# Moving splits, waits and buffers between engines in a one-core transformer layer: nine weight splits to GpSimd, a four-slot ring for the output weights, residual adds without a wait

**Trace summary.** One profiled execution on the slowest core, in us unless ns is written; L12 is line 12 of the kernel. 1 busy time (PEld: TensorE's weight loads), 2 busy tenths in 40 slices (PEclk: granted clock), 3 DMA queues, 4 the chain that ended last, 5 costly groups with the idle time before them and its releaser, 6 DMA issues.

```text
span 1419.9 us, 20517 instructions
## 1 busy us (share of the span) xinstructions
PE 1371.5 (97%) x7548; PEld 1232.9 (87%) x7548; DVE 806.2 (57%) x1201; ACT 701.2 (49%) x1409; POOL 434.2 (31%) x533
## 2 busy tenths in 40 slices
PE   7999989999999899999999999999999999999996
PEld 2899878999888878899998889999999999999995
DVE  4777677787768655245554456544435565344444
ACT  4867578787777633243333443433334443333332
POOL 3366648888878444440000001200000030000002
PEclk9999999999999999999999999999999999999998
DMA  9431101111111150164344333433333334333321
GB/s 347 144 99 53 35 25 43 42 43 28 35 38 38 55 221 1 60 236 148 148 162 149 119 119 119 165 141 122 118 126 126 127 126 162 125 139 119 118 89 45
DMA packets 50493, 154.63 MB, mean 109 GB/s; under 512 B 9848, under 2 KB 12440, under 8 KB 50424
## 3 DMA queue, kind: packets, MB, share of 16 engines
q1 hardware_dynamic: 49560, 150.60, 29.9%
q0 software_dynamic: 864, 3.15, 0.5%
HBM read 148.73 MB, written 4.83 MB: 108 GB/s over the span
## 4 chain that ended last, share of the span: by engine, by line
PE 63%; POOL 1%; DMA 0%; DVE 0%; issue 0%; ACT 0%; SPq 0%; DVEq 0%; POOLq 0%
PE bank L2071 28%; PE bank L2079 28%; PE bank L1792 7%; PE bank L1554 1%; DMA x<-in_w_o 0%; POOL x L1862 0%; PE bank L2093 0%; POOL stat L1866 0%; POOL stat L1886 0%; DVE wol L1749 0%; ACT woh L1718 0%; SPq L1674 0%; DVE x L2022 0%; DVE xn L2010 0%; POOL stat L1868 0%
## 5 line engine op out<-in xcount | busy, mean ns | idle before, releaser
L2071 PE MATMUL bank<-h2h,w1l 128*128 128x384 f32 x768 | 258.3, 336 | 0.0
L2071 PE MATMUL bank<-h2l,w1h 128*128 128x384 f32 x768 | 258.2, 336 | 0.0
L2071 PE MATMUL bank<-h2h,w1h 128*128 128x384 f32 x768 | 258.2, 336 | 0.0
L1862 POOL TENSOR_TENSOR x<-x,xn 128x512 f32<-128x512 f32 x12 | 20.6, 1747 | 726.5 <-DVE rTl L1980 499.8
L1969 DVE TENSOR_TENSOR w2l<-w2raw,w2h 128x1024 fp32r<-128x1024 f32 x95 | 118.6, 1249 | 169.5 <-ACT w2h L1900 169.5
L1900 ACT ACTIVATE w2h<-w2raw 128x1024 fp32r<-128x1024 f32 x95 | 100.8, 1061 | 191.3 <-PE bank L2079 191.3
L1907 ACT ACTIVATE relu<-bank 128x384 f32<-128x384 f32 x94 | 46.2, 491 | 287.6 <-PE bank L2071 287.6
L2079 PE MATMUL bank<-w2h,rTh 128*128 128x512 f32 x576 | 181.8, 396 | 0.0
L2079 PE MATMUL bank<-w2l,rTh 128*128 128x512 f32 x576 | 179.3, 392 | 0.0
L2079 PE MATMUL bank<-w2h,rTl 128*128 128x512 f32 x576 | 178.2, 390 | 0.0
L1976 DVE TENSOR_TENSOR sq<-relu 128x384 f32<-128x384 f32 x96 | 57.1, 595 | 179.6 <-ACT relu L1907 174.7
(11 more groups left out here) (273 smaller groups left out, 2777.1 us busy)
## 6 DMA issues: line engine op xcount, KB each, us to landing
w1raw<-in_w SPq DMA_DIRECT2D x96, 512.0 KB, 3.8
w2raw<-in_w SPq DMA_DIRECT2D x96, 512.0 KB, 4.6
ada_raw<-in_w_ada SPq DMA_DIRECT2D x24, 512.0 KB, 5.6
xn<-in_w_ada SPq DMA_DIRECT2D x16, 512.0 KB, 3.7
xin<-in_x SPq DMA_DIRECT2D x9, 512.0 KB, 4.5
x<-in_x SPq DMA_DIRECT2D x3, 1536.0 KB, 9.3
g_raw<-in_w_ada SPq DMA_DIRECT2D x8, 512.0 KB, 3.9
x<-in_w_o SPq DMA_DIRECT2D x6, 512.0 KB, 5.8
```

What stands on the lines that cost most here:

```text
L1862: nc.gpsimd.tensor_tensor(k.x[:, t, cut], k.x[:, t, cut], gated_half(t, i), ALU.add).then_inc(out_added, 1)
L2071: op = nc.tensor.matmul(bank[6 + s][:, 0:BN], w[0][s][x][:, c * P:(c + 1) * P], k.h2[b % 2][y_][:, c, :], start=n == 0, stop=n == 3 * DC - 1)
```

**Timings so far.**

| what | value |
|---|---|
| median of 3 runs (lowest, highest) | 1422.37 us (1419.74, 1423.92) |
| profiled execution, its own time | 1422.37 us |
| span of the profile | 1419.9 us |
| granted TensorE clock, mean | 0.991 |
| busy: TensorE, weight load | 1371.5 us (97%), 1232.9 us (87%) |
| busy: VectorE, ScalarE, GpSimd | 806.2 us (57%), 701.2 us (49%), 434.2 us (31%) |
| HBM read, written | 148.73 MB, 4.83 MB |

**Computes.**

```python
def trunk_layer(x, mod, p, rope, ctx):
    shift1, scale1, gate1, shift2, scale2, gate2 = jnp.split(mod, 6, axis=-1)
    h = rmsnorm(x, norm1) * (1 + scale1) + shift1
    proj = h @ w_in                      # 1024 -> 256 + 128 + 32 + 512
    q_a, kv_a, k_r, u = jnp.split(proj, ...)
    q = (rmsnorm(q_a, q_norm) @ w_qb)    # 8 heads, 64 + 32 wide
    ckv = rmsnorm(kv_a, kv_norm)
    ...
    attn = mla_attend(q_nope, q_rope, k_nope, keys_kr, v)
    pooled = pool_mix(u, w_pool, pool_scale)       # centred means over 2, 4, 8, 16 tokens
    x = x + gate1 * (jnp.concatenate([attn, pooled], axis=-1) @ w_o)
    h2 = rmsnorm(x, norm2) * (1 + scale2) + shift2
    x = x + gate2 * (jnp.square(jax.nn.relu(h2 @ w1)) @ w2)
    return x, ckv, k_rope
```

**Patch.** It has six parts. (1) The gate products `GATE_AT` 3 to 7 sit in steps 9, 12, 14, 16, 18 instead of 11, 13, 17, 19, 21. (2) The low parts of weights 8 to 16 are made on GpSimd instead of VectorE, in the same steps. (3) Both columns of the modulation are added before either gain is formed, and ScalarE's first modulation waits for both gains; TensorE's second transpose waits for the columns alone; VectorE's item order in step 1 is the general one. (4) The first two head weights are split on ScalarE in step 23 instead of 22. (5) The chunks of `w_o` go through four slots, two of `xn`, the buffer `hf` and the buffer `add1`, each reload waiting for the split of the chunk before it in the slot; before, chunks 2 to 7 had places of their own in `x`, all loads went out at once, and the second and third load of `x` waited for the splits. GpSimd's `mixer(1)` and what follows no longer wait for six split chunks. (6) In the MLP, GpSimd's residual adds of a finished block no longer wait for `r_ready` of the next block's first slab, and ScalarE's squares come after step 1 instead of step 2.

```diff
@@ -245,7 +245,7 @@
         N_AT = {3: 3, 4: 4, 7: 5, 9: 6, 13: 7, 15: 8}
         S_AT = {1: 0, 2: 1, 4: 2, 7: 3, 9: 4, 12: CACHE, 13: 5, 15: 6, 19: 7, 23: CTX}
         M_AT = {s + 3: m for s, m in U_AT.items() if m < 13}
-        GATE_AT = {3: 0, 5: 1, 7: 2, 11: 3, 13: 4, 17: 5, 19: 6, 21: 7}
+        GATE_AT = {3: 0, 5: 1, 7: 2, 9: 3, 12: 4, 14: 5, 16: 6, 18: 7}
         ROWS_BEHIND, WEIGHTS_BEHIND = {1: 0, 3: 1}, {5: 0, 7: 1, 9: 2, 11: 3}
         RAW_AT = {0: (8, 9, 10), 1: (11, 12, 13), 2: (14, 15, 16)}
         STEPS = 25
@@ -656,6 +656,8 @@
                 for s in range(STEPS):
                     if s - 1 in A_AT:
                         rs_qk(pool, A_AT[s - 1])
+                    for n in RAW_AT.get(s, ()):
+                        split_lo(n)
                     if s == 3:
                         pool.wait_ge(tabs_loaded, 112)
                         for g, w in enumerate(WINDOWS):
@@ -881,9 +883,8 @@
                         split_hi(WEIGHTS_BEHIND[b])
                 for n in range(4, DC):
                     split_hi(n)
-                act.wait_ge(gain_done, 2)
+                act.wait_ge(gain_done, 4)
                 modulate(0, 2)
-                act.wait_ge(gain_done, 4)
                 square(2)
                 for s in range(STEPS):
                     if s in M_AT:
@@ -907,7 +908,7 @@
                         gate_product(GATE_AT[s - 1])
                     for n in RAW_AT.get(s, ()):
                         split_hi(n)
-                    if s == 22:
+                    if s == 23:
                         split_head(0)
                         split_head(1)
                     if s == 24:
@@ -995,11 +996,6 @@
                     dve.wait_ge(mod.done, 4 * g + 4)
                     nc.vector.tensor_copy(mod.rows[:, g * 512:(g + 1) * 512], bank[4 + g][0:4, :]).then_inc(rows_done, 1)
 
-                def gain(j):
-                    dve.wait_ge(gain_done, 2 * j + 1)
-                    nc.vector.scalar_tensor_tensor(gain1[:, :, j], k.mod[:, DC:2 * DC, j], 1.0, k.cols[:, C_N1:C_N1 + DC],
-                                                   ALU.add, ALU.mult).then_inc(gain_done, 1)
-
                 def normed(t):
                     dve.wait_ge(x_rs, 2 * t + 2)
                     nc.vector.tensor_scalar(xin[:, t % 2, :], xin[:, t % 2, :], k.stat[:, t, 2:3], None, ALU.mult).then_inc(xn_ready, 1)
@@ -1015,13 +1011,6 @@
                         nc.vector.tensor_copy(hi, v).then_inc(h_hi, 1)
                         dve.wait_ge(h_hi, 2 * t + q + 1)
                         nc.vector.tensor_tensor(lo, v, hi.bitcast(F32), ALU.subtract).then_inc(h_ready, 1)
-
-                def split_lo(n):
-                    _, w, hi, lo = staged[n]
-                    dve.wait_ge(raw_hi, n + 1)
-                    if n == DC:
-                        dve.wait_ge(raw_done, DC)
-                    nc.vector.tensor_tensor(lo, wraw[:, n % 4, 0:w], hi.bitcast(F32), ALU.subtract).then_inc(raw_done, 1)
 
                 def projected(t):
                     kv, kr, kw = QL, QL + KVL, QL + KVL + ROPE
@@ -1171,11 +1160,12 @@
                 rows(3)
                 dve.wait_ge(cols_done, 4)
                 for j in range(2):
-                    if j:
-                        gain(0)
                     nc.vector.tensor_tensor(k.mod[:, 0:2 * DC, j], bank[2][:, 0:4 * DC].rearrange("p (b j) -> p b j", j=2)[:, :, j],
                                             k.cols[:, C_BADA:C_BADA + 2 * DC], ALU.add).then_inc(gain_done, 1)
-                gain(1)
+                dve.wait_ge(gain_done, 2)
+                for j in range(2):
+                    nc.vector.scalar_tensor_tensor(gain1[:, :, j], k.mod[:, DC:2 * DC, j], 1.0, k.cols[:, C_N1:C_N1 + DC],
+                                                   ALU.add, ALU.mult).then_inc(gain_done, 1)
                 h_split(0)
                 normed(2)
                 for s in range(STEPS):
@@ -1187,19 +1177,15 @@
                         pooled_low(M_AT[s])
                     if s == 0:
                         h_split(1)
-                    if s == 1:
-                        projected(A_AT[s - 1])
                     if s - 1 in X_AT:
                         h_split(X_AT[s - 1])
-                    if s - 1 in A_AT and s != 1:
+                    if s - 1 in A_AT:
                         projected(A_AT[s - 1])
                     if s - 1 in S_AT:
                         t = S_AT[s - 1]
                         small_lo(t, turned.index(t))
                     if s - 2 in U_AT:
                         pooled(U_AT[s - 2])
-                    for n in RAW_AT.get(s, ()):
-                        split_lo(n)
                     if s in GATE_AT:
                         gate_latent(GATE_AT[s])
                     if s == 24:
@@ -1488,7 +1474,7 @@
                     if b > 4 and b % 4 == 3:
                         columns(b // 4 - 1)
                 columns(3)
-                pe.wait_ge(gain_done, 3)
+                pe.wait_ge(gain_done, 2)
                 turn_x(1)
                 for s in range(STEPS):
                     if s in A_AT:
@@ -1605,7 +1591,8 @@
         add1 = sb("add", [P, 2, D // 2])
         gate1 = sb("gate1", [P, 2, D])
 
-        wor = [k.xn[:, 0, :], k.xn[:, 1, :]] + [k.x[:, t, :] for t in range(3, T)]
+        wor = [k.xn[:, 0, :], k.xn[:, 1, :], k.hf[:, :, :].rearrange("p a b -> p (a b)"), add1[:, :, :].rearrange("p a b -> p (a b)")]
+        NW = len(wor)
         x_loaded = [sem(f"res_loaded{i}") for i in range(3)]
         wo_loaded = k.wo_loaded
         wo_hi, wo_ready = sem("wo_hi"), sem("wo_ready")
@@ -1669,12 +1656,10 @@
 
         def out_sync(sp):
             for n in range(2, DC):
-                if n >= 4:
-                    sp.wait_ge(wo_loaded[n % 4], 16 * (n // 4))
-                sp.dma_start(wor[n], a["w_o"][W_O[n]]).then_inc(wo_loaded[n % 4], 16)
+                if n >= NW:
+                    sp.wait_ge(wo_ready, n - NW + 1)
+                sp.dma_start(wor[n % NW], a["w_o"][W_O[n]]).then_inc(wo_loaded[n % NW], 16)
             for i in range(3):
-                if i:
-                    sp.wait_ge(wo_ready, 2 + 3 * i)
                 sp.dma_start(k.x[:, 3 * i:3 * i + 3, :], a["x"][3 * i:3 * i + 3].rearrange("t p d -> p t d")).then_inc(x_loaded[i], 16)
 
         def out_gpsimd(pool):
@@ -1699,7 +1684,6 @@
                 nc.gpsimd.tensor_tensor(k.stat[:, t, 5:6], k.stat[:, t, 4:5], k.nhalf[:, 0:1], ALU.pow).then_inc(k.x2_rs, 1)
 
             mixer(0)
-            pool.wait_ge(wo_ready, DC - 2)
             for t in range(T):
                 if t + 1 < T:
                     mixer(t + 1)
@@ -1714,8 +1698,8 @@
             for n in range(DC):
                 if n == 2:
                     turned(0)
-                act.wait_ge(wo_loaded[n % 4], 16 * (n // 4 + 1))
-                nc.scalar.activation(wo[0][:, n, :], wor[n], ACT.Copy).then_inc(wo_hi, 1)
+                act.wait_ge(wo_loaded[n % NW], 16 * (n // NW + 1))
+                nc.scalar.activation(wo[0][:, n, :], wor[n % NW], ACT.Copy).then_inc(wo_hi, 1)
             turned(1)
             read_gate(nc, act, gate1[:, 0, :], bank[0:2], spread_done)
             act.wait_ge(spread_ready, 1)
@@ -1746,7 +1730,7 @@
                 if n == 2:
                     turned(0)
                 dve.wait_ge(wo_hi, n + 1)
-                nc.vector.tensor_tensor(wo[1][:, n, :], wor[n], wo[0][:, n, :].bitcast(F32),
+                nc.vector.tensor_tensor(wo[1][:, n, :], wor[n % NW], wo[0][:, n, :].bitcast(F32),
                                         ALU.subtract).then_inc(wo_ready, 1)
             turned(1)
             for j in range(2):
@@ -1869,7 +1853,6 @@
 
                 for b in range(NB - 1):
                     tiles = range(BLK * b, BLK * (b + 1))
-                    pool.wait_ge(r_ready, FC * (b + 1) + 1)
                     for t in tiles:
                         residual(t)
                     for t in tiles:
@@ -1941,7 +1924,7 @@
                     final = b == NB - 1
                     for j in range(4):
                         step(b, 0, j, first=b == 0)
-                        if b and j == 2:
+                        if b and j == 1:
                             squares(b - 1)
                     with act.Fori(1, FC // 4 - (1 if final else PEEL[b])) as i:
                         for j in range(4):
```

**Predicted.** The prediction took TensorE, busy 97% of the span, to bound nearly all of the kernel. It summed 1422.4 + 3.0 + 1.5 + 0.3 + 0.5 - 0.8 = 1426.9 us, range 1421.0 to 1431.5.

**Effect.** Change in run time: +1.4%.

| | before | after |
|---|---|---|
| median, same rounds | 1421.05 us | 1439.83 us |
| lowest, highest | 1417.86, 1423.92 | 1436.81, 1442.49 |
| ratio, 95% interval | | 1.0135 (1.0114 to 1.0156) |
| span of the profiled execution | 1419.9 us | 1436.7 us |
| granted clock, mean | 0.991 | 0.992 |

What follows compares the result with a forecast made beforehand.

Steps and rivals of the forecast that it cites:

- The residual adds collide with the first step of the next MLP block: End of MLP blocks 0 and 1: unheld adds slow VectorE's square and splits; TensorE waits 1.5 us per block, 3.0 for two.
- Most of the queueing on GpSimd in the opening is slack, 1.5 us: Opening: nine splits take GpSimd about 11.7 us, other work queues behind them, mostly slack; estimated 1.5 us on TensorE.
- The later first modulation adds 0.3 us: First modulation: forming it later was to add 0.3 us.
- The ring of four slots costs 0.5 us: Output projection: with four slots loads start later but share the queue less; the last chunks come 0.5 us later.
- all six loads were in flight: Output projection of the old kernel: chunk 4 was said to arrive at 502.6 with all six loads in flight.
- The earlier gate products win 0.8 us: End of the opening: the earlier gate products were to relieve it by 0.8 us.
- The way to the other side: VectorE without nine splits and late opening without gate work win 4 us, block ends cost 1: about 1419 us; faster 0.07.

**Why the prediction was wrong.**

The kernel took 18.8 us more (1439.83 against 1421.05 us), where 4.5 more was forecast. **The main cause is work that GpSimd now does beside VectorE at places where TensorE is waiting for VectorE: the weight splits in the opening and the residual adds at the end of MLP blocks 0 and 1.** With the nine weight splits alone back on VectorE the kernel took 1433.93 us, 5.9 less. With the residual adds held back again, and the squares that follow them one step later as before, it took 1432.52 us, 7.3 less. With these two and the ring of output weights undone it took 1424.45 us, against 1421.18 of the kernel before. By difference the ring is worth about 2.2 us of that (15.4 - 7.3 - 5.9); it wasn't undone by itself, the medians of the kernel before moved by 0.8 us between the rounds of these runs, and in the traces the ring's stretch is 2.7 us longer with it than without (15.18 against 12.52).

Step by step:

- **The residual adds collide with the first step of the next MLP block: right in mechanism, too small.** Predicted was 1.5 us for each of two block ends, 3.0 in all. In the trace the waits are 1.92 and 1.81 us. The adds start 0.8 us after VectorE's first gate product, much sooner than the 4 us after the block's last matmul that were predicted. The prediction gave the square 1.17 us, from a case in which it came late in an add. It took 1.60, as it came at 888.92, 0.1 us after the fourth add had begun, and that add ran to 890.1. The two places lengthened TensorE's stretches by 2.2 and 2.1 us, and in the profiled execution a stretch at 1.2 GHz fell right behind the second wait, for another 1.7. The whole part is worth 7.3 us by the run that undoes it, and 5.7 by its trace.
- **Most of the queueing on GpSimd in the opening is slack, 1.5 us: wrong, and the step whose reasoning failed.** The prediction followed GpSimd's own queue: nine splits, 11.7 us, with slack around them. It left out what it had itself used for the MLP, that VectorE's operations get longer beside GpSimd's. Five VectorE operations of 0.18 to 0.35 us stood next to three splits of 1.3 to 1.4 us, and three of them took 1.26 to 1.36 us. TensorE waited 3.67 us there for the first small transpose, and a stretch at 1.2 GHz fell behind that wait instead of earlier. With the old order of step 1 put back and the splits kept on GpSimd, the wait moved to the next tile (4.10 us) and the time was 1441.11 us; with the splits on VectorE and the new order it was 0.57 us.
- **The later first modulation adds 0.3 us: too small, if anything.** With the splits back on VectorE, TensorE's way from its first matmul to the first small transpose is still 0.85 us longer than before (47.38 for 46.53). That holds the order of step 1 too; the two were not told apart.
- **The ring of four slots costs 0.5 us: too small.** The prediction expected the load of the last chunk to start later but to share the queue less. It did start later: 8.6 us after the start of the output projection instead of 4.8. But it wasn't faster, with 5.6 us from issue to take-up for 5.8 before, and 4.9 to 6.9 in the six traces with the ring. So nearly the whole delay reached TensorE, and its way to the last chunk grew by 3.2 us (15.18 for 12.00). Part of the late issue is that the split of chunk 2, which frees a slot, comes late beside GpSimd's mixer split. With the mixer split alone held back again the load went out 7.2 us after the start, and the way was still 14.56 us. So most of the cost is the ring, whose reloads wait for splits. The remark that all six loads were in flight in the old kernel was a misreading; the last two went out only when earlier chunks had landed, at 499.26 and 500.60 us. What the loads of `x` right behind the last chunk add was not tested.
- **The earlier gate products win 0.8 us: wrong sign.** The way from the projection of tile 3 to the first scores of attention grew by 2.0 us. With the gates alone put back the time was 1436.87 us, 3.0 less, and in the trace 1.3 of it lies in that stretch. The last part of the opening did get shorter (39.93 us for 42.72), but 1.7 us of that is a stretch at 1.2 GHz fewer; the waits there fell by 1.2 us. Against it the gate work now stands in front of VectorE's pooled sums in the middle and beside them: one sum took 1.50 us for 0.42 next to GpSimd's gate sum, and TensorE waits 1.48 and 2.86 us for the mixer.
- **The way to the other side** (VectorE, rid of nine splits, wins 4 us) didn't come: VectorE's busy time did fall by 9.2 us, but the waits of TensorE for it grew.

The traces agree with what the Trainium skill says in "SBUF — State Buffer", section "Who interferes with whom". The port pair that VectorE shares with GpSimd is an exclusive lock. A VectorE instruction with two SBUF inputs contends with a GpSimd instruction that reads SBUF, and in VectorE's two-port modes whichever engine issues first holds the pair for its whole instruction. Here 0.28 us became 1.28 beside a split of 1.4 us (three in 4.21 us). The same section says that a VectorE operation with at most one SBUF input outside the two-port modes doesn't contend with GpSimd; here two gate products that read an accumulator bank took 1.28 us together next to GpSimd's adds, as they did in the kernel before without them.

**What to carry to other kernels.**

Before moving a VectorE operation to an idle GpSimd, list the VectorE operations that will run beside it and ask which of them TensorE waits for. In these traces a short one was held for up to one whole GpSimd operation, so three short ones in a row lost 3.1 us where a long one lost 1.1. The same GpSimd work may be free one step later: the adds slowed VectorE as much in the second step of an MLP block as in the first, and there nothing waited. A wait that looks needless, such as one on data that the operation doesn't read, may be what keeps two engines apart: take it out only after finding what will then overlap.

**What the runs showed that was not expected.**

- A short VectorE operation beside a row of GpSimd splits costs one split, not twice its own time: 0.35, 0.28 and 0.18 us became 1.36, 1.28 and 1.26, while beside the residual adds a long one of 1.23 us became 2.33.
- GpSimd is held up as well: four residual adds took 5.06 us where they stood mostly next to gate products that read the accumulator banks, and 7.58 us in the kernel before, next to VectorE's work in SBUF.
- Stretches at 1.2 GHz moved about from run to run. Behind the wait at the first down product of MLP block 2, 1.81 to 1.84 us in five traces, there was one in three of them and none in two; the one from about 40 us lasted 6.8 us in the trace before and 3.4 us in the one after, with a second one behind the new wait at 57.5 us.
- The last 0.5 MB load of the output weights took 4.9 to 6.9 us from issue to take-up in the six traces with the ring, and 5.8 us in the kernel before; the median load of w1 in the MLP landed in 3.7 us.
